# Crossing the borders between stages one token tile at a time in a two-block transformer kernel

### What does this kernel compute?

```python
def rms_norm(x, w):
    return x * lax.rsqrt(jnp.mean(x * x, axis=-1, keepdims=True) + EPS) * w

def swiglu(h, w_gate, w_up, w_down):
    return (jax.nn.silu(h @ w_gate) * (h @ w_up)) @ w_down

def first_block(x, mem, ...):            # second_block is alike, with its own mixers
    for l in range(DEPTH):               # DEPTH = 2
        x = x + 0.5 * swiglu(rms_norm(x, ffn1_norm[l]), ...)
        x = x + hybrid_mixer(rms_norm(x, mix_norm[l]), ...)
        x = x + memory_cross_attention(rms_norm(x, cross_norm[l]), rms_norm(mem, mem_norm[l]), ...)
        x = x + 0.5 * swiglu(rms_norm(x, ffn2_norm[l]), ...)
    return rms_norm(x, final_norm)
# second_block: FFN, NSA + dilated attention, FFN, FFN, latent attention (MLA), FFN, final norm
```

### What was edited?

Work at the borders is done by token tile (index i), and in each FFN the blocks 0, 1 and 21 are computed by tile, too. In these blocks a product of 512 moving columns becomes two of 256, and one of 256 becomes two of 128. The transposes of one tile go four to a PSUM bank, the parts are made per tile from operations of 128 columns, and the order of the engines is rewritten. The setup makes the first norm and the first splits per tile; x is loaded, and the output stored, in two transfers. The last products of an out-projection have the transposes of tile 0 before them.

```diff
+    def pe_turn(PE, n, i):
+        PE.wait_ge(*hat_done[n, i])
+        for q in range(2):
+            emptied = (h_act[n, i] if q == 0 else h_dve[n, i]) if n in PLAIN else h_lo[n, i, 4 * q + 3]
+            b = bank(PE, emptied, 2 * i + q)
+            for k in range(4):
+                t = PE.transpose(psum[:, b, k * P:(k + 1) * P], hat[:, i, (4 * q + k) * P:(4 * q + k + 1) * P], ident[:, :])
+            t.then_inc(*turned.tick((n, i, q)))
+    def act_turned(ACT, n, i):
+        ts = slice(i * P, (i + 1) * P)
+        for q in range(1 if n in PLAIN else 2):
+            ACT.wait_ge(*turned[n, i, q])
+            for k in range(4 * q, 4 * q + 4):
+                dst = hT if n in PLAIN else (heads_hi if n in CROSS else hT_hi)
+                t = ACT.activation(dst[:, k, ts], turned_tile(n, i, k), ACTF.Copy, scale=gain_of[n](k))
+            t.then_inc(*(h_act.tick((n, i)) if n in PLAIN else h_hi.tick((n, i, q))))
...
+    BY_TILE = (0, 1, FB - 1)
+    GU_TILE = {0: (4, 5), 1: (6, 7), FB - 1: (6, 7)}
+    def pe_gu(PE, f, b, i=None, js=(0, 1)):
+        n, s = FFN_NORM[f], b % 2
+        w = S if i is None else P
+        for j in js:
+            if i is None:
+                g, o = bank(PE, gu_sum[f, b, None], GU[s][j]), 0
+            else:
+                g, o = bank(PE, gu_sum[f, b, i], GU_TILE[b][i]) if j == 0 else GU_TILE[b][i], j * S
+            PE.wait_ge(*(gu_hi if b in BY_TILE else gu_lo)[f, b, j])
+            for k in range(KT):
+                if b == 0 and j == 0:
+                    PE.wait_ge(*h_lo[n, i, k])
+                PE.matmul(psum[:, g, o:o + 2 * w], gu_hi_t[:, s, j, k * P:(k + 1) * P], hT_parts[:, k, :, tokens(i)], start=(k == 0),
+                          stop=False, skip_group_check=True)
+            if b in BY_TILE:
+                PE.wait_ge(*gu_lo[f, b, j])
+            for k in range(KT):
+                t = PE.matmul(psum[:, g, o:o + w], gu_lo_t[:, s, j, k * P:(k + 1) * P], hT_hi[:, k, tokens(i)], start=False,
+                              stop=(k == KT - 1), skip_group_check=True)
+        if js[-1] == 1:
+            t.then_inc(*gu_done.tick((f, b, i)))
...
+    def pe_ffn(PE, f):
+        n = FFN_NORM[f]
+        if f in (0, 4):
+            pe_turn(PE, n, 0)
+        pe_gu(PE, f, 0, 0)
+        pe_gu(PE, f, 1, 0, (0,))
+        pe_turn(PE, n, 1)
+        pe_gu(PE, f, 1, 0, (1,))
+        pe_gu(PE, f, 0, 1)
+        pe_gu(PE, f, 1, 1)
+        pe_down(PE, f, 0)
+        for b in range(2, FB - 1):
+            pe_gu(PE, f, b)
+            pe_down(PE, f, b - 1)
+        pe_gu(PE, f, FB - 1, 0)
+        pe_down(PE, f, FB - 2)
+        pe_down(PE, f, FB - 1, (0,))
+        pe_gu(PE, f, FB - 1, 1)
+        if n + 1 not in (END1, END2):
+            pe_turn(PE, n + 1, 0)
+        pe_down(PE, f, FB - 1, (1,))
...
     def act_ffn(ACT, f):
...
+        act_hidden(ACT, f, last, 0)
+        act_next_dn_hi(ACT, f, FB)
+        act_squares(ACT, n + 1, 0)
+        act_hidden(ACT, f, last, 1)
...
     def dve_ffn(DVE, f):
...
+        dve_hidden(DVE, f, last, 0)
+        dve_ffn_x(DVE, f, 0)
+        dve_next_dn_lo(DVE, f, FB)
+        dve_norm(DVE, n + 1, 0)
+        dve_hidden(DVE, f, last, 1)
...
@@ def pe_out
+            if m == 7:
+                pe_turn(PE, n, 0)
@@ def pe_mla
         for i in range(NT):
+            if i == 1:
+                pe_turn(PE, n, 1)
             pe_project_N(PE, ("mla", "in", i), weights(("mla", "in"), KT, 416), 0, 416, i, hT, product_out["mla", "in", i], n)
```

More of the change, by code:

```diff
@@ L206, in signal @@
         return signals[-1]
-    x_in, mem_in, setup_in = signal("x_in", 16), signal("mem_in", 16), signal("setup_in", 16)
+    x_in = [signal(f"x_in{i}", 16) for i in range(NT)]
+    mem_in, setup_in = signal("mem_in", 16), signal("setup_in", 16)
     mix_in, wide_in, stored = signal("mix_in", 16), signal("wide_in", 16), signal("stored", 16)
@@ L254, in program @@
     END1, EVEN_NORM, MLA_NORM, END2 = 8, 10, 13, 15
+    PLAIN = tuple(MIX_NORM(l) for l in range(DEPTH)) + (EVEN_NORM, MLA_NORM)
+    CROSS = tuple(CROSS_NORM(l) for l in range(DEPTH))
     gain_of = {}
@@ L262, in program @@
     ffn_w += [tuple(a[f"ffn{n}_w_{part}_2"][l] for part in ("gate", "up", "down")) for l in range(DEPTH) for n in (1, 2)]
+    junk_used = {}
     def act_square(ACT, n, i, half):
-        ACT.wait_ge(*(x_in["x"] if n == 0 else x_new[n, i, half]))
-        if i > 0:
-            ACT.wait_ge(*squared[n, i - 1, half])
+        ACT.wait_ge(*(x_in[i]["x"] if n == 0 else x_new[n, i, half]))
+        if half in junk_used:
+            ACT.wait_ge(*squared[junk_used[half]])
+        junk_used[half] = n, i, half
         ACT.activation(squares_junk[half], x[:, i, half * 512:(half + 1) * 512], ACTF.Square, scale=float(D) ** -0.5,
@@ L277, in dve_norm @@
         r = stat[:, 4 + i:5 + i]
-        DVE.wait_ge(*squared[n, i, 1])
+        for half in range(2):
+            DVE.wait_ge(*squared[n, i, half])
         DVE.scalar_tensor_tensor(r, stat[:, 2 * i:2 * i + 1], EPS, stat[:, 2 * i + 1:2 * i + 2], ALU.add,
@@ L316, in act_plain @@
[L316 to L326, removed]
@@ new lines, in dve_turned @@
+    def dve_turned(DVE, n, i):
+        ts = slice(i * P, (i + 1) * P)
+        if n in PLAIN:
+            DVE.wait_ge(*turned[n, i, 1])
+            for k in range(4, KT):
+                t = DVE.tensor_scalar(hT[:, k, ts], turned_tile(n, i, k), gain_of[n](k), None, ALU.mult)
+            t.then_inc(*h_dve.tick((n, i)))
+            return
+        hi, lo = (heads_hi, heads_lo) if n in CROSS else (hT_hi, hT_lo)
+        for k in range(KT):
+            if k % 4 == 0:
+                DVE.wait_ge(*h_hi[n, i, k // 4])
+            DVE.scalar_tensor_tensor(lo[:, k, ts], turned_tile(n, i, k), gain_of[n](k), hi[:, k, ts].bitcast(F32),
+                                     ALU.mult, ALU.subtract).then_inc(*h_lo.tick((n, i, k)))
@@ L431, in dve_ffn_split @@
             dve_dn_lo(DVE, f, 0)
[L433 to L455, removed]
@@ L457, in pe_down, with tokens, gu_part @@
-    def pe_down(PE, f, b):
+    BY_TILE = (0, 1, FB - 1)
+    def tokens(i):
+        return slice(0, S) if i is None else slice(i * P, (i + 1) * P)
+    def gu_part(b, i, part):
+        if i is None:
+            return psum[:, GU[b % 2][0]:GU[b % 2][1] + 1, part * S:(part + 1) * S]
+        return psum[:, GU_TILE[b][i], :].rearrange("p (j c t) -> p j c t", j=2, c=2)[:, :, part, :]
+    GU_TILE = {0: (4, 5), 1: (6, 7), FB - 1: (6, 7)}
[3 more added lines that the diff above has]
+        for j in js:
+            if i is None:
+                g, o = bank(PE, gu_sum[f, b, None], GU[s][j]), 0
[9 more added lines that the diff above has]
+                PE.wait_ge(*gu_lo[f, b, j])
+            for k in range(KT):
+                t = PE.matmul(psum[:, g, o:o + w], gu_lo_t[:, s, j, k * P:(k + 1) * P], hT_hi[:, k, tokens(i)], start=False,
+                              stop=(k == KT - 1), skip_group_check=True)
+        if js[-1] == 1:
+            t.then_inc(*gu_done.tick((f, b, i)))
@@ L458, in pe_down @@
+    def pe_down(PE, f, b, tiles=(0, 1)):
         s, last = b % 2, b == FB - 1
@@ L463, in pe_down @@
         PE.wait_ge(*dn_lo[f, b])
[L464 to L467, removed]
+        for i in tiles:
+            PE.wait_ge(*hid_lo_done[f, b, i if b in BY_TILE else None])
+        for i in tiles:
+            for half in range(2):
+                for p, (l, r) in enumerate(((hid_hi_t, dn_hi_t), (hid_hi_t, dn_lo_t), (hid_lo_t, dn_hi_t))):
                     t = PE.matmul(psum[:, ACC[2 * i + half], :], l[:, s, i * P:(i + 1) * P],
@@ L470, in pe_down @@
                                   stop=(last and p == 2), skip_group_check=True)
-            if last:
-                t.then_inc(*dn_done.tick((f, b, i)))
+                if last:
+                    t.then_inc(*dn_done.tick((f, b, i, half)))
         if not last:
             t.then_inc(*dn_done.tick((f, b)))
-    def act_ffn(ACT, f):
[L477 to L499, removed]
@@ L501, in dve_ffn @@
-    def dve_ffn(DVE, f):
[L502 to L530, removed]
@@ new lines, in act_cross_sum, with act_gate, act_hid_hi @@
+    def act_cross_sum(ACT, f, b, i=None):
+        ACT.wait_ge(*gu_done[f, b, i])
+        ACT.activation(cross_t[:, b % 2, :, tokens(i)], gu_part(b, i, 1), ACTF.Copy).then_inc(*gu_cross.tick((f, b, i)))
+    def act_gate(ACT, f, b, i=None):
+        ACT.wait_ge(*gu_sum[f, b, i])
+        v = sums_t[:, b % 2, 0, tokens(i)]
+        ACT.activation(v, v, ACTF.Silu).then_inc(*gated.tick((f, b, i)))
+    def act_hid_hi(ACT, f, b, i=None):
+        ACT.wait_ge(*combined[f, b, i])
+        ACT.activation(hid_hi_t[:, b % 2, tokens(i)], hidden[:, b % 2, tokens(i)], ACTF.Copy).then_inc(*hid_hi_done.tick((f, b, i)))
@@ new lines, in act_hidden, with act_next_gu_hi, act_next_dn_hi @@
+    def act_hidden(ACT, f, b, i):
+        act_cross_sum(ACT, f, b, i)
+        act_gate(ACT, f, b, i)
+        act_hid_hi(ACT, f, b, i)
+    def act_next_gu_hi(ACT, f, b, j):
```

(180 more changed lines are left out.)

121 lines of the change are left out of this document (62 added, 59 removed).

### What does the profiler show before the change?

The page is one execution under the profiler, slowest core; times in us unless marked ns, Lnnn a source line. Parts: engine busy times, 40 slices in busy tenths (PEclk is TensorE's granted clock), DMA queues, the critical chain, the costliest instruction groups (busy, mean ns, idle before and its releaser), DMA issues.

```text
span 2549.3 us, 30661 instructions
## 1 busy us (share of the span) xinstructions
PE 2387.0 (94%) x12338; PEld 1949.4 (76%) x12338; DVE 1392.3 (55%) x2101; ACT 1167.3 (46%) x1928; POOL 33.7 (1%) x50
## 2 busy tenths in 40 slices
PE   7999997999999999979899899999899999987998
PEld 6888565778878885657788788786688788755886
DVE  5563764365665638643565665434466566434655
ACT  5453433354454535433454545314455455343553
POOL 0001000000000010000000000000000000000000
PEclk9999998999999999979899999979899999998999
DMA  7672331356656624214466466341466566413563
GB/s 225 185 230 81 133 120 49 129 165 191 184 170 187 206 99 161 100 37 145 137 193 198 135 198 195 125 133 67 124 184 188 174 180 192 160 51 106 174 198 108
DMA packets 446118, 383.59 MB, mean 150 GB/s; under 512 B 12558, under 2 KB 376091, under 8 KB 445851
## 3 DMA queue, kind: packets, MB, share of 16 engines
q1 hardware_dynamic: 445706, 380.58, 48.2%
q10 hardware_dynamic: 272, 1.05, 0.1%
HBM read 380.54 MB, written 1.05 MB: 150 GB/s over the span
## 4 chain that ended last, share of the span: by engine, by line
PE 86%; DVE 8%; ACT 4%; issue 1%; POOL 1%; DMA 1%; ACTq 0%; DVEq 0%; SPq 0%
PE psum L445 26%; PE psum L468 18%; PE psum L450 13%; PE psum L707 8%; PE psum L715 7%; PE psum L569 3%; PE psum L1262 2%; PE psum L676 2%; PE psum L698 1%; DVE arena_r L407 1%; DVE ring_r L554 1%; PE psum L629 1%; PE psum L298 1%; DVE hat L282 1%; PE psum L882 1%
## 5 line engine op out<-in xcount | busy, mean ns | idle before, releaser
L445 PE MATMUL psum<-arena_r 128*128 128x512 f32 x2816 | 709.8, 394 | 4.5 <-ACT arena_r L402 4.5
L445 PEld LDWEIGHTS psum<-arena_r 128*128 128x128 f32 x2816 | 522.9, 191 | 106.2 <-DVE arena_r L313 5.0
L468 PE MATMUL psum<-arena_r 128*128 128x512 f32 x2112 | 513.0, 392 | 6.5 <-DVE arena_r L517 6.5
L468 PEld LDWEIGHTS psum<-arena_r 128*128 128x128 f32 x2112 | 385.2, 188 | 82.5 <-issue 9.7
L407 DVE TENSOR_TENSOR arena_r<-gu_w,arena_r 128x1024 fp32r<-128x1024 f32 x352 | 429.1, 1222 | 7.6 <-ACT arena_r L402 7.6
L450 PEld LDWEIGHTS psum<-arena_r 128*128 128x128 f32 x2816 | 385.0, 191 | 27.5
L450 PE MATMUL psum<-arena_r 128*128 128x256 f32 x2816 | 393.4, 283 | 0.0
L485 ACT ACTIVATE arena<-psum 128x512 f32<-128x512 f32 x176 | 105.2, 597 | 626.9 <-PE psum L450 626.9
L510 DVE TENSOR_TENSOR arena<-psum,arena 128x512 f32<-128x512 f32 x176 | 121.6, 691 | 494.1 <-ACT arena L485 493.7
L402 ACT ACTIVATE arena_r<-gu_w 128x1024 fp32r<-128x1024 f32 x352 | 368.7, 1051 | 0.0
L418 DVE TENSOR_TENSOR arena_r<-dn_w,arena_r 128x1024 fp32r<-128x1024 f32 x176 | 214.5, 1219 | 3.5 <-ACT arena_r L413 3.5
(11 more groups left out here) (272 smaller groups left out, 2144.1 us busy)
## 6 DMA issues: line engine op xcount, KB each, us to landing
gu_w<-in_ffn_w_gate SPq DMA_DIRECT2D x176, 512.0 KB, 4.0
gu_w<-in_ffn_w_up SPq DMA_DIRECT2D x176, 512.0 KB, 5.4
dn_w<-in_ffn_w_down SPq DMA_DIRECT2D x176, 512.0 KB, 5.9
ring<-in_w_in SPq DMA_DIRECT2D x14, 2048.0 KB, 8.4
ring<-in_ev_w_in SPq DMA_DIRECT2D x5, 2048.0 KB, 8.0
ring<-in_cross_wk SPq DMA_DIRECT2D x4, 2048.0 KB, 9.7
ring<-in_cross_wv SPq DMA_DIRECT2D x4, 2048.0 KB, 9.3
ring<-in_w_out SPq DMA_DIRECT2D x4, 2048.0 KB, 8.5
```

Of the source, the lines that this page charges most:

```text
L445: PE.matmul(psum[:, g, :], gu_hi_t[:, s, j, k * P:(k + 1) * P], flat(hT_parts[:, k, :, :]), start=(k == 0), stop=False, skip_group_check=True)
L468: t = PE.matmul(psum[:, ACC[2 * i + half], :], l[:, s, i * P:(i + 1) * P], r[:, s, half * 512:(half + 1) * 512], start=(b == 0 and p == 0) ...
```

### What were the times without the change?

| what | before |
|---|---|
| median of the timed runs | 2550.63 us |
| profiled execution, its own time | 2550.61 us |
| span of the profiled execution | 2549.3 us |
| TensorE busy (PE) | 2387.0 us (94%) |
| VectorE / ScalarE busy | 1392.3 us (55%) / 1167.3 us (46%) |
| mean granted TensorE clock | 0.962 of full |
| gate and up products, L445 and L450 | 709.8 + 393.4 us, 2816 matmuls each |
| down products, L468 | 513.0 us, 2112 matmuls |
| share of the chain that ended last: PE / DVE / ACT | 86% / 8% / 4% |
| first matmul of the first FFN starts | 21.70 us |
| last matmul starts a group of 12 at, lasting | 2535.36 us, 3.00 us |

### What was expected?

The prediction took TensorE, busy for 94% of the span, to set the end. It summed 45 us removed against 22 us added to 23 us less, 2528 us, with a range of 2495 to 2565 us.

### Did it help?

The edit cost 1.0% of the run time.

The changed kernel takes 2573.85 us (median of five runs, 2572.74 to 2575.85), against 2549.17 us for the kernel before in the same comparison (2544.47 to 2551.09). The ratio is 1.0101 with a 95% interval of 1.0087 to 1.0115: about 1% slower.

What follows compares the result with a forecast made beforehand.

Steps and rivals of the forecast that it cites:

- high products: In 24 blocks, 16 matmuls of 512 columns become 32 of 256, adding 0.13 us a block, 3 us in all.
- the sum: Added time: 3 us high matmuls, 16 us low matmuls, 3 us smaller operations on other engines; 22 us in all.
- the price of a 128-column low product: In 24 blocks by tile: taken as 0.08 us, between 0.065 and 0.118; adds 0.65 us a block, 16 us in all.
- strongest way to the other side: Narrow matmuls keep wide price, late splits stall: 45 + 3 + 3 + 10 us against 45 gained, 2567 us; slower chance 0.19.
- late splits that stall the first blocks: In the FFNs' first blocks, part of the strongest way to the other side: 10 us added.
- full gain of 45 us: At the borders and ends: 32 us of waits, 8 us of clock and 5 us at start and tail removed.
- smaller operations on the other engines: On engines other than TensorE: they add 3 us.
- 32 us of waits: At the borders: three quarters of TensorE's 42.5 us of waits for normalised tiles and last hidden values go.
- 8 of clock: After border gaps: half speed for some 2 us costs 1 us, 12 us over 12 borders, of which 8 us are gained.
- 5 at the ends: The first FFN's start and the 11 us tail after the last matmul give some 5 us.
- the quarter that stays: Of 42.5 us of waits, a quarter stays: at an FFN's end tile 1's hidden values have only eight transposes as cover.

### Why was the prediction wrong?

**The main cause.** The change made the kernel 1% slower (2549.2 to 2573.9 us) because it bought overlap at the borders with narrow matmuls, of which the low-weight ones are hardly cheaper than those twice as wide. Halving the moving columns of the low-weight products from 256 to 128 took the distance from 0.119 to 0.106 us while their number doubled: 1.50 us in each of 24 blocks, 36 us. With the high products, cut from 512 columns to 256, it is 1.86 us a block, 44.6 us. With the narrow matmuls alone put into the old kernel, in the old order, it took 2605.2 us against 2550.6, ratio 1.0200 (1.0176 to 1.0224). The whole change stands at 1.0101, so the new order earned about 1% back, some 25 us (16 to 35 us by the ends of the two intervals), which is less than the price. Against the forecast of 23 us less, the miss of 48 us has two parts of like size: the narrow matmuls cost 26 us more than the sum had for them, and the new order earned 25 us less.

**The step that failed: the price of a 128-column low product.** The prediction put the distance of two low products at 0.08 us, a value between 0.065 (in proportion to the columns) and 0.118 (held by the weight load, as 30-column float32 matmuls were), for 16 us in all. It measured 0.106 us, for 36 us; high and low together the narrow matmuls cost 44.6 us where the sum had 19. The prediction's strongest way to the other side had the low products at 45 us, and that part of it is close to what happened; its other part, late splits that stall the first blocks for 10 us, is not (one wait of 2.1 us for low parts of a tile), and its total of 2567 us was still too low because it kept the full gain of 45 us. The row that pointed to the load, 32 float32 matmuls of 30 columns in 3.78 us, was at hand; taking the middle of two mechanisms gave a number that neither has. Two runs settled which one it is: with 64 moving columns eight took 0.81 us instead of 0.85, with 64 weight columns 0.47. The weight load holds the narrow matmul, as far as a run can tell that halves the output rows with the weight columns. The Trainium skill, "TensorE: Matmul & The Clock Gate", section "LDWEIGHTS (loading the stationary operand)", gives a load as the number of weight columns over 1.2, in ns; that is 107 ns for 128 columns and 53 ns for 64, and the measured 106 and 59 ns lie near them (with 128 weight columns and only 64 moving ones the distance was 101 ns, a little under the rule). An estimate by that rule would have put the low products of this case at 107 ns.

**The high products were nearly right.** The sum had 3 us for 32 matmuls of 256 columns in place of 16 of 512; at 0.126 us each they cost 4 x 1.01 - 2 x 1.84 = 0.36 us a block, 9 us. The 3 us for smaller operations on the other engines were not measured by themselves; they are inside what the new order earned.

**The gain at the borders was half of the forecast.** The prediction had 45 us: 32 us of waits, 8 of clock, 5 at the ends. The order earned some 25 us by the comparison of ratios, and 20 us by distances (44.6 us less the 24.6 us by which the profiled span grew). Of these 20 us, 10.3 are idle time of TensorE (162.3 to 152.0 us); the other 9.7 are an estimate from its busy time, which grew by 34.9 us where the narrow matmuls alone add 44.6, and goes with the higher clock. So the 8 us for the clock were about right, by that estimate, and the 32 us of waits were not: those that it counted fell by 12.1 us, from 42.5 to 30.4. Where one FFN follows another the order earned 12.3 us over three borders. Over the eight borders into and out of the four stretches with mixers it earned only 4.2 us, and the clock inside the mixers drifts by as much. Two things stood against it. First, at the four borders from an out-projection to an FFN the waits for tiles did not fall at all (11.7 us before, 13.7 after): transposes put ahead of ready products in TensorE's queue wait there for their norm, 3.17 us at the last border, since VectorE made the low weights of block 1 before tile 0's residual add. With only that split moved behind the norm the kernel took 2559.05 us, ratio 1.0032 (1.0020 to 1.0044), about 15 us less; this is the second cause, and it was not in the prediction. The kernel is still 0.3% slower than before without it. Second, at an FFN's end the second tile's hidden values have only eight transposes to hide behind. The prediction named this and was right about it, but it kept it within the quarter that stays. With the transposes the wait is 1.46 us at each of six FFNs; at the two that a final norm follows no transposes stand there, and it is 2.36 us. That makes 13.5 us in all against 6.5 before.

**The overlap itself was real.** Norms by tile with every block whole again, and tile 0's transposes behind the FFN's last down product, took 2610.3 us, ratio 1.0232, with 80.9 us of waits for tiles and low parts, where the changed kernel has 19.0. So the blocks by tile and that order hide some 60 us of a chain, but of a chain that splitting the norms had first made longer: the kernel before waited 36.0 us there. That is a likely reason why a count of the old kernel's waits promised more than the change could return; no run shows it by itself.

**The clock.** The mean granted clock did rise, from 0.962 to 0.971. The longer gaps still cost it: behind the 3.17 us wait it reads 0.50 (1.2 GHz), and with the wait cut to 0.90 us, by moving one weight split, it stays at 1.00. Of the 15 us that this brought, 9.9 us in the profiled executions are idle time, and 4.6 us are busy time of the same instructions, which goes with the clock (its mean went from 0.971 to 0.973). The Trainium skill, "TensorE: Matmul & The Clock Gate", section "What's actually happening", says that activity releases the throttle and that an idle engine is at 1.2 GHz; the two rows agree.

### What carries over to other kernels?

Before a product is cut into narrower pieces to cover a wait, price the pieces by their weight load: with 128 weight columns a fp32r matmul of 128 moving columns took 0.106 us and one of 256 took 0.119, so a product of 256 columns cut into two of 128 costs 1.8 times as much. Count what it costs over all places where it is done against the waits it can hide, and take a wide block where the cover isn't needed. Where an engine takes its work in program order, as TensorE's products here, work set ahead of ready work must itself be ready: look at what the other engines do just before they release it, here two weight splits of 2.35 us together that stood in front of a 0.68 us add and cost 15 us over four borders. And count the waits border by border: here the same change took nearly all of them away behind an FFN and none behind an out-projection.

### What did the runs show of the hardware that was not expected?

The distance of fp32r matmuls with 128 x 128 weights was 0.230, 0.119, 0.106 and 0.101 us for 512, 256, 128 and 64 moving columns, and 0.059 us for 128 moving columns with 128 x 64 weights. High products of 256 columns, read as two runs of 128, took 0.126 us between narrow low ones, and 0.123 us in rows of sixteen. At the first FFN the distances were nearly doubled at first, until 26.9 us with 128 moving columns in the low products and until 45.6 us with 64, in one run, where the start grew by 9.4 us; what decided this was not settled. The granted clock of identical instructions also differed between executions: with the narrow matmuls alone in the old kernel four executions took 2596.5 us at 0.967 to 2609.1 us at 0.959.
